# Sample scores of the 16-dilated attention group moved from TensorE to VectorE, with keys gathered in 512-byte runs

**Profile.** How to read it: one execution, slowest core, us unless ns; L and a number is a source line. 1 busy time by engine, 2 the same in 40 slices (tenths; PEclk the granted TensorE clock), 3 DMA queues, 4 the chain that set the end, 5 groups by cost and what they waited for, 6 DMA issues and landing times.

```text
span 1453.4 us, 30671 instructions
## 1 busy us (share of the span) xinstructions
PE 1442.4 (99%) x11246; PEld 1406.9 (97%) x11246; DVE 795.8 (55%) x1272; ACT 669.7 (46%) x1112; POOL 344.9 (24%) x349
## 2 busy tenths in 40 slices
PE   9999999999999999999999999999999999999997
PEld 9999999999889999999999999999998899999997
DVE  6555446855445755554455554477555476555443
ACT  6444344454554644434454443445545445444442
POOL 1322112212115232221032221121121163222200
PEclk9999999999999999999999999999999999999999
DMA  9885566898764788546788845669878458884563
GB/s 340 333 299 173 171 201 204 330 329 297 264 213 149 267 325 302 168 142 198 237 299 308 280 150 178 203 218 331 285 275 295 168 191 293 309 285 145 161 196 113
DMA packets 94977, 349.78 MB, mean 241 GB/s; under 512 B 12336, under 2 KB 23984, under 8 KB 92208
## 3 DMA queue, kind: packets, MB, share of 16 engines
q1 hardware_dynamic: 94752, 348.64, 70.6%
q10 hardware_dynamic: 144, 0.03, 0.0%
HBM read 343.51 MB, written 94.37 MB: 301 GB/s over the span
## 4 chain that ended last, share of the span: by engine, by line
PE 95%; POOL 2%; issue 1%; DVE 1%; ACT 1%; DVEq 0%; ACTq 0%; POOLq 0%
PE ps L662 29%; PE ps L663 29%; PE ps L664 29%; PE ps L916 2%; PE ps L930 2%; POOL ma L1630 1%; PE ps L772 1%; PE ps L855 1%; POOL mlo L1633 0%; PE ps L818 0%; PE ps L780 0%; PE ps L845 0%; ACT whi L1059 0%; PE ps L823 0%; PE ps L1034 0%
## 5 line engine op out<-in xcount | busy, mean ns | idle before, releaser
L1289 DVE TENSOR_TENSOR wlo<-raw,whi 128x1024 fp32r<-128x1024 f32 (+2 forms) x412 | 482.8, 1172 | 385.6 <-ACT whi L1059 385.1
L662 PE MATMUL ps<-xhi,whi 128*128 128x320 f32 x2048 | 639.1, 312 | 0.0
L664 PE MATMUL ps<-xhi,wlo 128*128 128x320 f32 x2048 | 632.8, 309 | 0.0
L663 PE MATMUL ps<-xlo,whi 128*128 128x320 f32 x2048 | 632.7, 309 | 0.0
L1059 ACT ACTIVATE whi<-raw 128x1024 fp32r<-128x1024 f32 (+2 forms) x412 | 395.8, 963 | 302.2 <-PE ps L664 300.1
L662 PEld LDWEIGHTS ps<-xhi,whi 128*128 128x128 f32 x2048 | 384.4, 188 | 8.8 <-issue 7.9
L663 PEld LDWEIGHTS ps<-xlo,whi 128*128 128x128 f32 x2048 | 384.6, 188 | 0.1
L664 PEld LDWEIGHTS ps<-xhi,wlo 128*128 128x128 f32 x2048 | 384.4, 188 | 0.0
L662 PE MATMUL ps<-act_hi,whi 128*128 128x320 f32 x704 | 217.5, 309 | 0.0
L663 PE MATMUL ps<-act_lo,whi 128*128 128x320 f32 x704 | 217.5, 309 | 0.0
L664 PE MATMUL ps<-act_hi,wlo 128*128 128x320 f32 x704 | 217.5, 309 | 0.0
(11 more groups left out here) (160 smaller groups left out, 1176.5 us busy)
## 6 DMA issues: line engine op xcount, KB each, us to landing
out_new_a_sample<-in_cache_a SPq DMA_DIRECT2D x128, 510.0 KB, 5.5
raw<-in_ffn_gate SPq DMA_DIRECT2D x87, 512.0 KB, 4.0
raw<-in_ffn_up SPq DMA_DIRECT2D x87, 512.0 KB, 4.9
raw<-in_w_in SPq DMA_DIRECT2D x80, 512.0 KB, 4.8
kvc<-in_kcache SPq DMA_DIRECT2D x52, 512.0 KB, 6.6
kvc<-in_vcache SPq DMA_DIRECT2D x52, 512.0 KB, 5.7
raw<-in_ffn_down SPq DMA_DIRECT2D x64, 384.0 KB, 3.2
raw<-in_ffn_down SPq DMA_DIRECT2D x64, 320.0 KB, 3.0
```

Of the source, the lines that this page charges most:

```text
L662: pe.matmul(out, w0, hi, start=first, stop=False)
L663: pe.matmul(out, w0, lo, start=False, stop=False)
L664: return pe.matmul(out, w1, hi, start=False, stop=last)
L1289: nc.vector.tensor_tensor(wlo[:, (base + s) % RING, 0:tiles * P], raw[:, (base + s) % RAW, 0:tiles * P], whi[:, (base + s) % RING, 0:tiles ...
```

**Starting point.**

| | before |
|---|---|
| time, median of 3 | 1457.51 us |
| profiled execution, its own time | 1455.57 us |
| its span | 1453.4 us |
| granted TensorE clock, mean | 0.998 of full speed |
| busy: PE, DVE, ACT, POOL | 99%, 55%, 46%, 24% |
| chain that ended last | PE 95%, POOL 2%, issue 1%, DVE 1%, ACT 1% |
| DVE busy in 300 to 350 us (mixer of the first layer) | 5.11, 7.21, 5.12, 4.16, 5.57 of 10 us each |
| DMA share in the same five stretches | 0.99, 0.87, 0.58, 1.01, 0.70 |

**Computes.**

```python
def _dilated_sample(q, k_new, v_new, buf, window, dil):
    N, T, H, Dh = q.shape
    Lb = buf.shape[1]
    kc = jnp.concatenate([buf[:, :, 0], k_new], axis=1)
    vc = jnp.concatenate([buf[:, :, 1], v_new], axis=1)
    idx = Lb + jnp.arange(T)[:, None] - dil * jnp.arange(window // dil + 1)[None, :]
    kg = kc[:, jnp.maximum(idx, 0)]
    vg = vc[:, jnp.maximum(idx, 0)]
    s = jnp.einsum('nthd,ntjhd->nhtj', q, kg, preferred_element_type=jnp.float32)
    p, lse = _softmax_stats(s, (idx >= 0)[None, None])
    o = jnp.einsum('nhtj,ntjhd->nthd', p.astype(vg.dtype), vg)
```

**Patch.** The eight key tiles of group 3 per half no longer go through TensorE. Instead each key is laid out by row: one partition per (sequence, head, token) of a half, and per partition 64 runs (one per feature) of 128 floats, gathered from the same key array in 8 row tiles per half by 8 DMAs each (16 partitions, 8 runs of 512 bytes each), in a ring of 3 buffers. VectorE multiplies each run by one query feature and adds it into one of 4 accumulators; a reduction sums these, and a shuffle puts the rows in the order of the other scores. The queries get into this layout by 16 small matmuls per layer against an identity. Softmax probabilities are scaled by 1/denominator on ScalarE (step "M") one unit later instead of on VectorE; the gate's 0.5 and +1 are folded into later operations; the cache ring has 4 buffers; stores of new values and copies of caches a1 and b are issued later; `qm` holds both halves at once.

```diff
-KV_RING = 5
+KV_RING = 4
+ROW_RING = 3
...
-TILES = {10: 4, 12: 4, 15: 5, 18: 5, 21: 4, 23: 4, 26: 4, 28: 4, 30: 5, 32: 4, 34: 4, 36: 5}
+TILES = {12: 3, 15: 2, 18: 3, 21: 2, 26: 4, 28: 4, 30: 5, 32: 4, 34: 4, 36: 5}
+ROW_TILES = {9: 1, 10: 1, 11: 2, 12: 1, 13: 1, 14: 1, 15: 1, 16: 2, 17: 2, 18: 1, 19: 2, 20: 1}
 FILL_Q = 6
+SPREAD_Q = 8
...
-            steps.append(("K" if tile < 2 * CT else "V", tile))
+            steps.append(("K" if tile < 2 * CK else "V", tile))
             tile += 1
-            if tile == CT:
-                steps += [("E", SA0), ("Q", 1)]
-            if tile in (3 * CT, 4 * CT):
-                steps.append(("Y", SA0 + tile // CT - 3))
+            if tile in (CK, 2 * CK):
+                steps.append(("E", SA0 + tile // CK - 1))
+            if tile in (2 * CK + CT, 2 * CK + 2 * CT):
+                steps.append(("Y", SA0 + (tile - 2 * CK) // CT - 1))
         steps.append(("w", u))
+        for _ in range(ROW_TILES.get(u, 0)):
+            steps.append(("D", row))
+            row += 1
         steps += norm
-        if u == FILL_Q:
-            steps.append(("Q", 0))
+        merged = [("M", n) for _k, n in norm]
+        if u in (FILL_Q, FILL_Q + 1):
+            steps.append(("Q", u - FILL_Q))
+        if u == SPREAD_Q:
+            steps.append(("P", 0))
...
-def cache_load_places():
+def load_places(kinds, ring, first, later, count):
     at, last = {}, 0
     for kind, n in STEPS:
         if kind == "U":
             last = n
-        if kind in ("K", "V"):
+        if kind in kinds:
             at[n] = last
-    return [8 + n for n in range(KV_RING)] + [min(at[n - KV_RING] + 7, 55) for n in range(KV_RING, N_KV)]
-
-
-KV_PLACE = cache_load_places()
+    return [first + 2 * n for n in range(ring)] + [at[n - ring] + later for n in range(ring, count)]
+
+
+KV_PLACE = load_places("KV", KV_RING, 9, 8, N_KV)
+KB_PLACE, VB_PLACE = 31, 33
+ROW_PLACE = load_places("D", ROW_RING, 8, 9, N_ROW)
...
+            def load_row_tile(L, n):
+                half, j = divmod(n, RT)
+                first = (2 * L + half) * CT + CK
+                for c in range(2):
+                    for b in range(4):
+                        src = bass.AP(tensor=kpre.tensor,
+                                      offset=kpre.offset + (first * P + j * 8) * NB * P + (4 * c + b) * P,
+                                      ap=[[HD * NB * P, 2 * NT], [NB * P, 8], [1, P]])
+                        p0 = HALF * b + 2 * NT * c
+                        sp.dma_start(kvr[p0:p0 + 2 * NT, n % ROW_RING, :].rearrange("p (d r) -> p d r", d=8), src)\
+                            .then_inc(kvr_in[n % ROW_RING], 16)
...
-                        sp.dma_start(vb[:, :, :], vpre_b(L)).then_inc(vb_in, 16)
-                        sp.dma_start(kb[:, :], one(a["kcache_b"][at(L), :, :])).then_inc(kb_in, 16)
+                    for n in range(N_ROW):
+                        if ROW_PLACE[n] == v:
+                            if n >= ROW_RING:
+
+                                sp.wait_ge(row_mac, macs(L, n - ROW_RING + 1))
+                            load_row_tile(L, n)
+                    if v == KB_PLACE:
+                        sp.wait_ge(row_mac, macs(L + 1, 0))
+                        sp.dma_start(kb, one(a["kcache_b"][at(L), :, :])).then_inc(kb_in, 16)
+                    if v == VB_PLACE:
+                        sp.dma_start(vb, vpre_b(L)).then_inc(vb_in, 16)
                     for n in range(N_KV):
                         if KV_PLACE[n] == v:
-                            if n < 2 * CT:
-                                src = kpre[at(L * 2 * CT + n), :, :]
+                            if n < 2 * CK:
+                                half, i = divmod(n, CK)
+                                src = kpre[at((2 * L + half) * CT + i), :, :]
                             else:
-                                src = vpre[at(L * 2 * CT + n - 2 * CT), :, :]
+                                src = vpre[at(L * 2 * CT + n - 2 * CK), :, :]
                             if n >= KV_RING:
 
                                 sp.wait_ge(kvc_used, L * N_KV + n - KV_RING + 1)
                             sp.dma_start(kvc[:, n % KV_RING, :], one(src)).then_inc(kvc_in[n % KV_RING], 16)
                     for n, u in enumerate(KV_UNITS):
-                        if u + ROWS_LATER + 8 == v:
+                        if v == (u + ROWS_LATER + 8 if COLS[u][0] == "k" else 40 + n // 2 * 2):
                             store_kv(L, n)
-                    if 14 <= v < 22:
-
-                        name, rows = ("a1", "b")[v % 2], slice((v - 14) // 2 * P // 4, ((v - 14) // 2 + 1) * P // 4)
+                    if 44 <= v < 52:
...
+                def spread_queries():
+                    pe.wait_ge(qm_done, L * 2 + 2)
+                    for half in range(2):
+                        for c in range(2):
+                            for b in range(4):
+                                mm = pe.matmul(ps[HALF * b:HALF * (b + 1), BK_O, half * HD:(half + 1) * HD],
+                                               qm[:, half, b, K_FULL[2], 2 * NT * c:2 * NT * c + HALF],
+                                               const[:, C_ID2:C_ID2 + HD], start=half == 0 and c == 0,
+                                               stop=c == 1, skip_group_check=True)
+                    mm.then_inc(q_spread, 1)
...
+                    elif kind == "M":
+                        act.wait_ge(s_rden, L * NI + n + 1)
+                        for j in range(segments(n)[1]):
+                            part = segment(n, j)
+                            mm = nc.scalar.activation(part, part, ACT.Copy, scale=rden[:, j:j + 1])
+                        mm.then_inc(s_norm, 1)
...
+                def row_tile(n):
+
+                    half, j = divmod(n, RT)
+                    count, w = 8, P
+                    tile = kvr[:, n % ROW_RING, :].rearrange("p (m w) -> p m w", m=count)
+                    by = qrow[:, half, :]
+                    per_layer = len(range(n % ROW_RING, N_ROW, ROW_RING))
+                    dve.wait_ge(kvr_in[n % ROW_RING], (L * per_layer + n // ROW_RING + 1) * 8 * 16)
+                    if j == 0:
+
+                        dve.wait_ge(qrow_done, L + 1)
+                        if half:
+                            dve.wait_ge(ksum_done, L * 2 + 1)
+                    for m in range(count):
+                        to = acc[:, m % N_ACC * w:(m % N_ACC + 1) * w]
+                        one = by[:, j * count + m:j * count + m + 1]
+                        if j == 0 and m < N_ACC:
+                            mm = nc.vector.tensor_scalar(to, tile[:, m, :], one, None, ALU.mult)
+                        else:
+
+                            dve.wait_ge(row_mac, macs(L, n) + m - N_ACC + 1)
+                            mm = nc.vector.scalar_tensor_tensor(to, tile[:, m, :], one, to, ALU.mult, ALU.add)
+                        mm.then_inc(row_mac, 1)
+                    if j == RT - 1:
+                        dve.wait_ge(row_mac, macs(L, n + 1))
+                        parts = acc[:, 0:N_ACC * w].rearrange("p (a w) -> p w a", a=N_ACC)
+                        nc.vector.tensor_reduce(krow[:, :], parts, mybir.AxisListType.X, ALU.add).then_inc(krow_done, 1)
+                        dve.wait_ge(krow_done, L * 2 + half + 1)
+                        by_head = [NT * 2 * (p // 16) + 2 * (p % NT) + p // NT % 2 for p in range(HALF)]
+                        nc.vector.stream_shuffle(sc[:, half, SA_ROW:N_SA], krow[:, :], by_head).then_inc(ksum_done, 1)
...
-                            dve.wait_ge(rope_done, L * 17 + 6)
-                        else:
-                            dve.wait_ge(kvc_used, L * N_KV + CT)
+                        dve.wait_ge(rope_done, L * 17 + 6)
                         new = slice(SEQ + HALF * n, SEQ + HALF * (n + 1))
...
+                    elif kind == "D":
+                        if n == 0:
+                            dve.wait_ge(qturn_done, L + 1)
+                            by_token = [2 * NT * (p // (2 * NT)) + NT * (p % 2) + p // 2 % NT for p in range(HALF)]
+                            nc.vector.stream_shuffle(qrow[:, :, :].rearrange("p f d -> p (f d)"),
+                                                     qturn[:, :, :].rearrange("p f d -> p (f d)"), by_token)\
+                                .then_inc(qrow_done, 1)
+                        row_tile(n)
...
-                        dve.wait_ge(s_rden, L * NI + n + 1)
-                        for j in range(segs):
-                            mm = nc.vector.tensor_scalar(segment(n, j), segment(n, j), rden[:, j:j + 1], None, ALU.mult)
-                        mm.then_inc(s_norm, 1)
...
-                    nc.vector.tensor_tensor(ma[:, m % 2, :], ps[:, ba, 0:TOK], gate(2 * m), ALU.mult)
-                    nc.vector.tensor_tensor(mb[:, m % 2, :], ps[:, bb, 0:TOK], gate(2 * m + 1), ALU.mult)\
-                        .then_inc(taken, 1)
```

(119 more changed lines are left out.)

20 lines of the change are left out of this document (7 added, 13 removed).

**Effect.** Slower: a run takes 8.0% more time than it did.

The changed kernel takes 1573.11 us (median of 4 runs, 1570.83 to 1576.01) against 1457.69 us before (median of 4 runs). It is 1.0798 times as long, 95% interval 1.0786 to 1.0810: 115 us slower.

What follows compares the result with a forecast made beforehand. The prediction took TensorE to set the time (busy 99% of the span): 1457.5 less 14 us saved plus 4 us of stalls (about 2 us per layer) gave 1447.5, say 1448 us, range 1440 to 1474.

Steps and rivals of the forecast that it cites:

- the slack of the weight ring: Units 9 to 20: SyncE's lag of 13 us about equals three units TensorE has in hand; stall 2 us per layer.
- What TensorE saves: Both layers: 32 cached-key tiles leave TensorE at 0.47 us each, 15.1 us; less 1 us for spreading queries, 14 us.
- SyncE's issues: Loads 18 to 27, each layer: 104 gather issues beside about 28 others, at 0.5 us 66 us, against some 53 us.
- The queries' spreading: On TensorE, the spread of the queries gives back 64 small instructions, taken as 1 us in all.
- VectorE's work: Units 9 to 20: 128 added multiply-adds per layer take 29 us, in about 60 us where VectorE idled 45%.
- The way to the slower side: SyncE's gather issues cost 0.6 to 0.7 us, TensorE starves 13 us or more per layer: about 1470; slower 0.33.

**Why the prediction was wrong.**

The prediction was 1448 us, a small gain, with 1440 to 1474 as its range; the measured time is 1573.1 us. What failed is the overlap: the prediction let the slack of the weight ring absorb SyncE's lag in issuing the gathers. The main cause is how the gathered keys are loaded: with each row tile loaded by one DMA of full 4 KB rows, and nothing else changed, the kernel took 1508.9 us, 64.2 us less. The second is a cache ring of 4 buffers where there were 5: with five buffers and each reload one place earlier, and the gathers as in the change, it took 1526.6 us, 46.5 us less. With both it took 1473.2 us, against 1457.3 us before.

**What TensorE saves: 14 us.** The price of 0.47 us per key tile was read from the trace before, and nothing contradicts it, but no run shows it alone. It would have given 1443.5 us. Even the best of the trial kernels, with one large-run DMA per row tile, five cache buffers and the multiply-adds cut to 16 of 128 columns, took 1463.6 us, 20 us above. Removed work is saved time only as long as TensorE stays fed.

**SyncE's issues: price right, consequence wrong.** The prediction took 0.5 us per gather issue and 66 us for the loads of units 18 to 27. The trace has 0.43 us for most issues, 0.54 us on average over those 104 (56.6 us in all), and about 71 us with the weight, cache and store issues among them. The step that failed was the next: that the resulting lag of 13 us "about equals the three units (11 to 15 us) that TensorE has in hand", leaving a stall of 2 us per layer. It compared two totals. In the trace the engines stand in a circle: VectorE makes a weight remainder, this releases the next place in SyncE's program, SyncE spends about 0.5 us on each of 8 or 16 issues, the last DMA lands some 6 us later (median from issue to landing 5.7 us, up to 12.1 us), and VectorE, which runs in order, waits for it before it adds and before it makes a later weight remainder. VectorE waited 67.9 us for rows, and the stretch of those ten loads lasted 84 us (292.2 to 376.5 us) where 53 us had been allowed. TensorE then stood for up to 14.9 us at a time, where 2 us per layer had been expected. With one DMA of 4 KB rows per tile VectorE's waits for rows fell to 11.4 us, and the time by 64.2 us.

The Trainium skill, DMA: Bandwidth & Descriptors, section "Queues, rings and completion order", says that SyncE and ScalarE each have a DMA queue of their own on the same 16 DMA engines; no run here issued the gather from ScalarE.

**The DMA engines' side of the gather was not priced at all.** The prediction counted SyncE's time for issues only. Full DMA engines moved 377 GB/s before and 217 to 226 GB/s with the gathers in flight. The size of the runs alone doesn't make this drop: with 512-byte runs but one DMA per tile, engines shown as full (share 1.05, 310 to 330 us) moved 343 GB/s, and with eight DMAs of 4 KB runs (share 1.05, 320 to 340 us) 287 GB/s. Small runs cost 12.0 us of the kernel's time with one DMA per tile, and 27.6 us with eight; eight DMAs instead of one cost 36.6 us with large runs and 52.2 us with small ones. The trace with one small-run DMA per tile is near it, 343 GB/s against 377, 9% less, though other transfers are in both windows; the 40 to 42% with eight go further than this overhead. In the change neighbouring partitions also read 256 KB apart, in the kernel with one small-run DMA per tile 4 KB apart, and the runs of one partition lie 4 KB apart in the change and 512 KB apart there; what these steps cost was not tried alone, and it may be in the 27.6 and the 52.2 us.

**The cache ring was overlooked.** The change cut the ring from 5 to 4 buffers and issues each reload one place later. Units 30 and 36 use five value tiles each. With four buffers the fifth needs the buffer of the first tile of the same unit, and its load comes in SyncE's program only behind a weight unit that this unit's VectorE work releases. TensorE waits for a whole load inside the unit, 5.3 to 6.1 us once in each of these units of both layers and 23.8 us in all with a short fifth wait. With five buffers these waits were gone. The diff showed both numbers, and the prediction held neither against the five tiles. The depth of the ring and the place of the reload were not tried apart.

**The queries' spreading was priced as work, not as a wait.** The prediction took 1 us for both layers; its matmuls take 1.08 us in each. But TensorE reaches them in unit 8 before VectorE has written the masked queries, and stood 5.8 us and 5.3 us there. VectorE was busy 9.8 of 10 us at that place before the change already, and the change put the second half's copies there too. In the best trial kernel the wait is 5.3 us in each layer, and in the 5 us after it TensorE, busy throughout, was granted 0.57 and 0.55 of full speed, about 2.2 us lost. By this estimate the spreading costs about 8 us per layer more than predicted, and this is most of the 20 us by which that kernel stayed above 1443.5 us. That is read from the trace, not tried.

**VectorE's work: named, and right in kind.** Predicted were 29 us for 128 multiply-adds; eight take 2.19 us, so 128 take 35 us. With one large-run DMA per row tile VectorE was busy 19.66 of 20 us (310 to 330 us). Cut to 16 of 128 columns, in the kernel with these loads and five cache buffers, the multiply-adds gave 9.6 us back.

**The way to the slower side** (issues of 0.6 to 0.7 us, 1470 us) had the right engine, but not its price (0.54 us were measured), and a fifth of the size: 26.5 us over 1443.5, where the measured time is 130 us over it. It too stopped at SyncE's total.

**The clock was left out.** TensorE's busy time rose by 20.3 us with 14 us of work taken away, and its granted clock over the span fell from 0.998 to 0.964. So about 34 us of the loss is work done at the lower clock after waits, an estimate that rests on the 14 us.

**What to carry to other kernels.**

When work moves off the limiting engine, follow one buffer round: who releases its load, how long the issues before it in the same queue take, how long the landing takes, and who, running in order, waits for it before releasing the next. If that round is longer than its share of the slack, totals that seem to fit don't help. Count the queue's time for issues and the DMA engines' time for many small DMAs and small runs as separate prices, and hold every ring's depth against the most buffers that one step uses. Price each wait of TensorE with the slow clock behind it.

**What the runs showed of the hardware that was not expected.**

- An issue from SyncE's queue took 0.42 to 0.43 us (medians) whether the DMA moved 64 KB in 16 rows, 512 KB in 128 rows, or 512 KB in 1024 runs. The number of issues is what SyncE pays for.
- The rate of full DMA engines hung on how a load was cut more than on the size of its runs: 377 GB/s before; 343 GB/s with gathers as one 512 KB DMA of 512-byte runs; 287 GB/s with eight DMAs of 4 KB runs; 217 to 226 GB/s with eight DMAs of 512-byte runs, which also read at other addresses. Other transfers are in each of these windows.
- With five cache buffers instead of four, TensorE's idle time fell by 30.5 us and the kernel's time by 46.5 us. The granted clock fell to 0.50 in a wait of 13 us, and was 0.55 to 0.57 over the 5 us of work after a wait of 5.3 us.
